# Two buffers for an expert's turned activations, the last block turned ahead, and scatter products issued in pairs

## What was changed

1. ATH and ATL get a second buffer. Block j writes and reads the one with number j % 2.
2. On TensorE the last iteration of the loop leaves `down(5)` out. Behind the loop stand the first half of `down(5)` (piece 38), the turn of block 6, the second half of `down(5)` (piece 39), and `down(6)`.
3. On ScalarE `round_turned(6)` moves from the end of the expert to ahead of the rounding of piece 41. On VectorE `low_turned(6)` moves in the same way.
4. The scatter products are issued two at a time, behind the second, fourth, sixth and eighth group of three matmuls of `up(0, 1)`.

The transfers are the same and in the same order.

```diff
--- before.py
+++ after.py
@@ -372,8 +372,8 @@
         HGL = sb("HGL", [P, KC, P], F32R)
         SILU = sb("SILU", [P, COLS])
         AM = sb("AM", [P, COLS])
-        ATH = sb("ATH", [P, 4, P], F32R)
-        ATL = sb("ATL", [P, 4, P], F32R)
+        ATH = sb("ATH", [P, 2, 4, P], F32R)
+        ATL = sb("ATL", [P, 2, 4, P], F32R)
         SEL = sb("SEL", [P, 3, P], F32R)
         GSEL = sb("GSEL", [P, 3, P])
         GST = sb("GST", [P, T])
@@ -1185,7 +1185,8 @@
                                                 wh[:, i, :], wl[:, i, :], c == 0, c == KC - 1)
                                     if i == 3:
                                         ins.then_inc(piece_used, 1)
-                                    if j == 1 and kind == 0:
+                                    if j == 1 and kind == 0 and c % 2:
+                                        scatter(at, c - 1)
                                         scatter(at, c)
 
                         def turn_block(j):
@@ -1201,17 +1202,17 @@
                                 ins = turn(psum[b][:, k * P:(k + 1) * P], AM[:, k * P:(k + 1) * P], P)
                             ins.then_inc(turn_done, 1)
 
-                        def down(j):
+                        def down(j, parts=(0, 1)):
 
                             pe.wait_ge(turned, at(EB, j + 1))
-                            for i in range(2):
+                            for i in parts:
                                 wh, wl = piece(2, j, i)
                                 for half in range(2):
                                     if j == 0 and i == 0:
                                         pe.wait_ge(y_copied, at(2, 1 + half))
                                     for k in range(2):
                                         cols = slice(half * 512, (half + 1) * 512)
-                                        ins = three(psum[4 + half][:, :], ATH[:, 2 * i + k, :], ATL[:, 2 * i + k, :],
+                                        ins = three(psum[4 + half][:, :], ATH[:, j % 2, 2 * i + k, :], ATL[:, j % 2, 2 * i + k, :],
                                                     wh[:, k, cols], wl[:, k, cols], j == 0 and i == 0 and k == 0,
                                                     j == EB - 1 and i == 1 and k == 1)
                                 ins.then_inc(piece_used, 1)
@@ -1234,12 +1235,14 @@
                             up(1, j)
                             if j == EB - 1:
                                 turn_gathered(at(2, 4))
-                            if j >= 1:
+                            if 1 <= j < EB - 1:
                                 down(j - 1)
 
                             if j in (EB - 3, EB - 2):
                                 gather_rows(j - EB + 3, at(1, 2))
+                        down(EB - 2, (0,))
                         turn_block(EB - 1)
+                        down(EB - 2, (1,))
                         down(EB - 1)
                     def scatter(at, m):
 
@@ -1533,10 +1536,12 @@
 
                         def round_turned(j):
                             act.wait_ge(turn_done, at(EB, j + 1))
-                            A(ATH[:, :, :].rearrange("p k s -> p (k s)"), psum[6 + (j > 0) * (j + 1) % 2][:, :],
+                            A(ATH[:, j % 2, :, :].rearrange("p k s -> p (k s)"), psum[6 + (j > 0) * (j + 1) % 2][:, :],
                               ACT.Copy).then_inc(turned_high, 1)
 
                         for q in range(NPC):
+                            if q == NPC - 1:
+                                round_turned(EB - 1)
                             round_piece(q)
                             if q == NSPLIT - 1:
                                 copy_sum(at)
@@ -1555,7 +1560,6 @@
                                     A(SILU[:, :], psum[2 * (j % 2)][:, :], ACT.Silu).then_inc(esilu_ready, 1)
                         for half in range(2):
                             high_gathered(half, at(2, 3 + half))
-                        round_turned(EB - 1)
                     with act.Fori(0, NPASS) as p:
                         with act.If(p < passes):
                             with act.Fori(0, NE) as e:
@@ -2103,10 +2107,12 @@
 
                         def low_turned(j):
                             dve.wait_ge(turned_high, at(EB, j + 1))
-                            rest(ATL[:, :, :].rearrange("p k s -> p (k s)"), psum[6 + (j > 0) * (j + 1) % 2][:, :],
-                                 ATH[:, :, :].rearrange("p k s -> p (k s)")).then_inc(turned, 1)
+                            rest(ATL[:, j % 2, :, :].rearrange("p k s -> p (k s)"), psum[6 + (j > 0) * (j + 1) % 2][:, :],
+                                 ATH[:, j % 2, :, :].rearrange("p k s -> p (k s)")).then_inc(turned, 1)
 
                         for q in range(NPC):
+                            if q == NPC - 1:
+                                low_turned(EB - 1)
                             dve.wait_ge(high_ready, at(NPC, q + 1))
                             rest(WL[:, q % NSPLIT, :], eraw[q % NRAW], WH[:, q % NSPLIT, :]).then_inc(low_ready, 1)
                             for j in range(EB):
@@ -2131,7 +2137,6 @@
                                 add_scattered(at, range(4, KC))
                         for half in range(2):
                             low_gathered(half, at(2, 3 + half))
-                        low_turned(EB - 1)
                     with dve.Fori(0, NPASS) as p:
                         with dve.If(p < passes):
                             with dve.Fori(0, NE) as e:
```

## The computation

```python
def swiglu(h, w1, w3, w2):
    return (jax.nn.silu(h @ w1) * (h @ w3)) @ w2

def moe(h, router, w1, w3, w2):
    logits = (h @ router).astype(jnp.float32)
    vals, idx = lax.top_k(logits, TOP_K)
    gates = jax.nn.softmax(vals, axis=-1)
    y = jnp.zeros_like(h)
    for e in range(N_EXPERTS):
        g_e = jnp.sum(jnp.where(idx == e, gates, 0.0), axis=-1, keepdims=True).astype(h.dtype)
        y = y + g_e * swiglu(h, w1[e], w3[e], w2[e])
    return y

def block(x, c, pos, lw, ffn, conv_buf, gla_s, ret_s, past):
    mod = jax.nn.silu(c) @ lw['w_ada'] + lw['b_ada']
    sh1, sc1, g1, sh2, sc2, g2 = jnp.split(mod[:, None, :], 6, axis=-1)
    h = rms_norm(x, lw['norm1_g']) * (1 + sc1) + sh1
    mix, conv_new, k, v, logf, gla_new, ret_new = mix_layer(h, pos, lw, conv_buf, gla_s, ret_s, past)
    x = x + g1 * mix
    h = rms_norm(x, lw['norm2_g']) * (1 + sc2) + sh2
    x = x + g2 * ffn(h)
    return x, (conv_new, k, v, logf, gla_new, ret_new)
```

## Baseline

| | us |
|---|---|
| median of 3 runs | 2249.26 |
| lowest, highest | 2247.94, 2251.69 |
| the profiled execution | 2248.67 |
| its span | 2246.9 |
| TensorE busy | 1998.4 (89%) |
| VectorE busy | 1487.3 (66%) |
| ScalarE busy | 996.3 (44%) |

### One profiled run, no edit

How to read it: one execution, slowest core, us unless ns; L and a number is a source line. 1 busy time by engine, 2 the same in 40 slices (tenths; PEclk the granted TensorE clock), 3 DMA queues, 4 the chain that set the end, 5 groups by cost and what they waited for, 6 DMA issues and landing times.

```text
span 2246.9 us, 26096 instructions
## 1 busy us (share of the span) xinstructions
PE 1998.4 (89%) x9816; PEld 1517.5 (68%) x9816; DVE 1487.3 (66%) x1522; ACT 996.3 (44%) x1033; POOL 254.4 (11%) x191
## 2 busy tenths in 40 slices
PE   5998678889998984787789999999999999999998
PEld 2784235679996752354667777777777778777776
DVE  1298463445554894534368788787877868788786
ACT  1211311234422213201057666676666667666664
POOL 1159400000002495000000000000000000000000
PEclk9895686799999966865879999999999999999999
DMA  9468473155507691441249899897997979899892
GB/s 366 173 256 291 187 263 123 60 166 180 181 19 283 232 360 38 188 161 67 75 160 362 299 341 341 300 355 293 341 343 284 357 279 355 298 347 345 290 365 110
DMA packets 238516, 552.21 MB, mean 246 GB/s; under 512 B 14792, under 2 KB 43632, under 8 KB 234096
## 3 DMA queue, kind: packets, MB, share of 16 engines
q1 hardware_dynamic: 224736, 475.96, 59.1%
q0 software_dynamic: 5920, 70.23, 8.0%
q10 hardware_dynamic: 7792, 5.08, 0.7%
HBM read 546.16 MB, written 5.08 MB: 245 GB/s over the span
## 4 chain that ended last, share of the span: by engine, by line
PE 46%; DVE 6%; issue 5%; ACT 3%; DVEq 0%; ACTq 0%
PE bank L787 12%; PE bank L789 11%; PE bank L788 11%; DVE WL L1628 2%; ACT WH L1532 2%; PE bank L755 2%; PE bank L1154 2%; PE bank L1076 1%; PE bank L1252 1%; PE bank L813 1%; PE bank L780 1%; PE bank L1006 1%; PE bank L978 0%; DVE Y L2098 0%; PE bank L805 0%
## 5 line engine op out<-in xcount | busy, mean ns | idle before, releaser
L1628 DVE TENSOR_TENSOR WL<-ring_low,WH 128x2048 fp32r<-128x2048 f32 x369 | 838.7, 2290 | 277.8 <-ACT WH L1532 195.2
L1532 ACT ACTIVATE WH<-ring_low 128x2048 fp32r<-128x2048 f32 x336 | 637.9, 1917 | 259.7 <-PE bank L789 259.7
L787 PE MATMUL bank<-WH,HGH 128*128 128x512 f32 x896 | 369.3, 412 | 16.3 <-DVE WL L1628 16.3
L789 PE MATMUL bank<-WH,HGL 128*128 128x512 f32 x896 | 350.5, 391 | 0.0
L788 PE MATMUL bank<-WL,HGH 128*128 128x512 f32 x896 | 349.9, 391 | 0.0
L787 PEld LDWEIGHTS bank<-WH,HGH 128*128 128x128 f32 x896 | 168.7, 188 | 59.7 <-DVE WL L1628 23.4
L787 PE MATMUL bank<-WH,ATH 128*128 128x512 f32 x448 | 186.8, 417 | 24.4 <-DVE ATL L1628 24.4
L789 PEld LDWEIGHTS bank<-WH,HGL 128*128 128x128 f32 x896 | 168.5, 188 | 36.6
L788 PEld LDWEIGHTS bank<-WL,HGH 128*128 128x128 f32 x896 | 168.9, 189 | 32.3
L788 PE MATMUL bank<-WL,ATH 128*128 128x512 f32 x448 | 181.4, 405 | 0.0
L789 PE MATMUL bank<-WH,ATL 128*128 128x512 f32 x448 | 180.8, 404 | 0.0
(11 more groups left out here) (364 smaller groups left out, 2819.5 us busy)
## 6 DMA issues: line engine op xcount, KB each, us to landing
ring_low<-moe_w SPq DMA_DIRECT2D x336, 1024.0 KB, 6.3
ring_low<-ffn_w SPq DMA_DIRECT2D x33, 1024.0 KB, 5.3
ring_low<-w_ada SPq DMA_DIRECT2D x16, 2048.0 KB, 15.3
ring_high<-w_ada SPq DMA_DIRECT2D x8, 2048.0 KB, 16.5
ring_low<-w_in SPq DMA_DIRECT2D x7, 2048.0 KB, 17.5
ring_low<-w_out SPq DMA_DIRECT2D x4, 2048.0 KB, 11.2
ring_high<-w_in SPq DMA_DIRECT2D x3, 2048.0 KB, 8.6
C<-consts SPq DMA_DIRECT2D x1, 1174.0 KB, 18.4
```

The source lines that it names most:

```text
L787: mm(out, sh, mh, start=start, stop=False)
L789: return mm(out, sl, mh, start=False, stop=stop)
L1532: A(WH[:, q % NSPLIT, :], eraw[q % NRAW], ACT.Copy).then_inc(high_ready, 1)
L1628: return tt_(out, full, high.bitcast(F32), ALU.subtract)
```

## Timing with the edit

The edit saved 1.7% of the run time.

| | us |
|---|---|
| median after, 4 runs | 2210.97 (2209.39 to 2213.8) |
| median before, 4 runs | 2249.03 (2247.94 to 2251.69) |
| after / before | 0.983, 95% interval 0.9813 to 0.9847 |
| the profiled execution after, its span | 2209.39, 2207.6 |

The change makes the kernel 38 us faster, where 42 were forecast (2207, range 2198 to 2222).

A forecast was written before the change was run, and what follows sets the result against it. TensorE was taken to bound the expert layer, plus the wait at each expert's end and small scatter waits. Savings of 35.4, 6.0 and 0.75 us sum to 42.2, giving 2206.5, hence 2207 us, range 2198 to 2222.

The forecast's parts named there:

- The mechanism and the chain: Expert's end: block 6 turned before piece 39; ScalarE's queue then delays piece 0, wait 1.0 us; 3.9 us less per expert.
- The last expert's end: Eighth expert, with no next expert to wait for: its end shrinks from 14.64 to 8.60 us, 6.0 less.
- The clock: Expert's end: clock stays at 2.4 GHz after the shorter wait; 24 matmuls take 5.44 us, not 7.21.
- The sum: Expert layer: seven experts save 35.4 us, the eighth's end 6.0, the first's scatter 0.75; together 42.2 us.
- The rival that the clock still falls: Seven expert ends: clock falls despite the shorter wait, each losing about 1.7 us; 2219 us, chance 0.10.
- The scatter in twos: Pieces 4 and 5 of each expert: paired scatter products cut waits for VectorE's adds into Y; 0.75 us less.
- waits for its second add: Rival in pieces 4 and 5: scatter pairs wait for VectorE's second add, so pairing brings nothing; 2213 us, chance 0.13.
- The table switch: ScalarE at the expert's end: table load takes 1.28 us with no drain; a drain would add 9.7 us in all.
- The dearer switch: Rival at seven expert ends: table switch costs more than its record, up to 9 us; 2216 us, chance 0.04.
- the DMA bound: Rival in the expert layer: weight transfers fall behind; at 320 GB/s the kernel takes 2264 us, chance 0.03.
- the case without a new wait: Rival at the expert's end: WH of piece 0 comes earlier than chained, so no wait; 2199 us, chance 0.05.

The follow-up runs named there:

- the filled wait: The kernel before with 13 extra matmuls, read by nobody, on TensorE behind the turn of block 6; measured 2231.27 us.
- The early-gathering kernel: The changed kernel with HGH copied ahead of block 6's ATH copy, and HGL ahead of WL of piece 41; measured 2200.99 us.

## Looking back

### Why the prediction was right

**The mechanism and the chain: right.** From the start of the turn of block 6 to the next expert's piece 0 I had worked out 9.60 us; the trace has 1410.68 - 1401.06 = 9.62. The wait that takes the old one's place is where I put it, with the queue that I named, and of 0.81 us where 1.0 was in the sum, the difference being how a record's end is drawn. Piece 41's WL was in time as foreseen (1406.42, needed at 1406.99). The early-gathering kernel confirms the chain.

**The last expert's end: right.** I had 8.60 us from the turn's start to the issue behind the last matmul; it is 2194.88 + 0.23 - 2186.46 = 8.65:

```profile
2186.46 0.60 PE L755 MATMUL bank<-C,AM 128*128 128x128 f32 x4
...
2194.88 0.39 PE L789 MATMUL bank<-WH,ATL 128*128 128x512 f32 x1
```

**The clock: right in size, wrong in its reason.** The sum counted 2.1 us an expert for slow matmuls, and the filled wait measures 2.08. But I had tied the fall to the wait's length ("It fell after each of the eight waits of 3.3 us, and stayed at 2.4 GHz through the stretch with the 0.81 us wait"). The kernel with twos alone has the same waits and no fall. The rival that the clock still falls was therefore judged on too little: 0.81 us proved short enough, but 1.94 us would not have been, and the kernel before could have had these 17 us without any shorter wait. That the term came out as a gain of the early turn at all is in part luck: it needed a kernel before whose passes fell at all eight ends. The argument for that rival from the turn block had the places wrong: before, the turn stood right ahead of the long wait; now it ends at 1401.66, 8 us ahead of the new one, with pieces 39 to 41 between. So the change tests nothing about turns.

**The scatter in twos: mis-sized.** From piece 4 to the piece behind the GSEL turns I had 10.2, so 0.75 us less; measured 1433.10 - 1422.66 = 10.44, so 0.51 less. The count held at each step within 0.12 (s6 issued at 8.34 where I had 8.24, the AM turn at 9.47 for 9.40, GSEL at 9.96 for 9.84). About half of the miss is that drift of 0.12; the larger half is the last term, three turns of GSEL at 0.33: from their start to the next piece it is 0.48, and the kernel before already showed 0.52 in 1440.91 and 1441.43. In these pieces no scatter product waits for its second add, so that rival is out.

**The sum.** An expert was to take 130.61 and takes 130.91 between the turns of block 6: 7 x 0.3 = 2.1 us. Of each 0.3, 0.24 are the scatter. With 0.24 for the first expert's scatter and 0.6 by which the expert layer began later in this execution (GSEL is first turned at 1170.80, before at 1170.67, though 0.5 had been saved by then), that is the 2.9 us between 2206.5 and 2209.39. The median lies 1.6 above the profiled execution where 0.6 was allowed, which is the rest of the 4 us by which 2207 was too low.

**The table switch:** the load begins 0.03 us behind the second copy to HGH (1403.99 + 1.07, 1405.09), and takes 1.28. The drain that the Trainium skill, page "ScalarE: Activation LUTs", section "What ACT_TABLE_LOAD costs", adds to it does not show here either: WH of piece 0 starts at 1406.38, 0.01 us behind the load. The dearer switch is out. So are the DMA bound, as the queue carried 343 GB/s in the middle of an expert and no engine there waited for a transfer, and the case without a new wait.

### What to carry to other kernels

When a wait is taken away, follow the queue of each engine that now has to be earlier: here the next thing late was a copy in ScalarE's queue, and moving it by one place brought 1.0 us an expert, twice what the scatter pairs did; so did moving a Silu. Before a gain is put down to an edit, look at the granted clock in both traces: 17 of these 38 us were slow matmuls behind a wait; a run with the wait filled with idle matmuls had them gone too, and so had one that merely made the loop's pass 0.5 us shorter. And before two parts of a change are given a price each, run each alone: here their gains, 32 and 18, do not add up to 38. A comparison of lengths per loop pass says more than the medians where another part of the kernel varies by several us.

### What the runs showed of the hardware

The same wait of 3.05 us of TensorE, at the same place of the same loop, was followed by a stretch at 1.2 GHz in all, some or none of the eight passes, as the pass took 135.67 and 136.81, 135.01, or 133.07 us. A wait of 1.94 us was followed by one and a wait of 2.00 us was not, in one execution. One fall costs about 1.6 us (135.7 against 134.1), and in three of the seven passes of the kernel before 2.8 to 2.9 (136.4 to 136.5 against 133.59 with the wait filled). Waits of 0.81 us were never followed by one.
